# A hybrid attention, mLSTM and expert layer: 64 more frames by fetched expert rows, one-hots moved to ScalarE

## The chip, the cores and the metric

The kernel runs on one core of a Trainium2 chip. The metric is the device time of one execution in microseconds (us), as a median of several runs. The engines are TensorE (PE in the profile, its weight loads PEld), VectorE (DVE), ScalarE (ACT), GpSimd (POOL) and SyncE (SP), which only issues transfers. Each engine works through its own list of instructions in order and waits on semaphores.

## The reference

One layer over 512 prompt frames and 32 sample frames of 1024 numbers: attention and an mLSTM, merged and added to the stream, then a retrieval of experts, which is where the change lies. Cut to that part:

```python
q = (xb @ wq).reshape(nb, 8, 2, 64)                      # 8 heads, two halves
s = jnp.einsum('nhpd,hpkd->nhpk', q, sub_keys)           # 128 keys for each half
sv, si = lax.top_k(s, 16)
cand = sv[:, :, 0, :, None] + sv[:, :, 1, None, :]       # 16 x 16 sums
fv, fi = lax.top_k(cand.reshape(nb, 8, 256), 16)
eidx = ...                                               # expert = 128 * i + j
g = jax.nn.softmax(fv, axis=-1)
act = jax.nn.gelu(jnp.einsum('nhkd,nd->nhk', expert_u[eidx], xb))
out = jnp.einsum('nhk,nhkd->nd', g * act, expert_v[eidx])
```

So every frame picks 8 x 16 = 128 of 16384 experts, multiplies its vector with their u rows, and adds their v rows with weights. All is float32.

## The kernel before

After the first part (projections, attention, mLSTM, merge, the queries) come two long stages over all 16384 experts in 128 blocks of 128.

**The u stage** (`search`, steps n = 0 to 128). In step n TensorE multiplies u block n with the N = 448 dense columns (three prompt tiles of 128 frames and half of a fourth): `Hidden.product`, 24 products of 448 columns, high and low parts of each float32. For it VectorE transposes block n + 2 (L1286) and subtracts the high part of block n + 1 (`split_low`, L1298), ScalarE rounds the high part (`split_high`, L1293) and takes the gelu (L1314), and SyncE loads u blocks and stores the gelus into `hidden` in DRAM.

Beside this the same steps search: VectorE sorts scores in *pieces* (`sort`, about two dozen per tile of 128 frames), five tiles in the order sample, 3, 0, 1, 2. Where a tile's picks are known, `routing` builds for each frame (column) a 128 x 128 matrix of weights: GpSimd makes a one-hot of i (`first`, L1531), VectorE a one-hot of j times the weight (`second`, L1749), TensorE multiplies the two (`route`, L1573), ScalarE copies the result into `dense` (L1618), SyncE stores groups of 16 columns. Four columns are a *batch*.

The sample frames and the other half of tile 3 are not dense. For them GpSimd fetches rows: `Gathered.fetch` (L1224) gathers 128 u rows, one per partition, by an index column, into one of RING = 3 slots, and VectorE multiplies and sums them with the frames' vectors (`dot`, L1234). There are ALL = PICKS + MORE = 32 + 64 = 96 such row sets. Which step holds which piece, batch, row product and fetch is fixed by a table, `Plan`, from assumed costs.

**Between the stages** SyncE loads four v blocks and reads the first octet (8 blocks) of `hidden` and of `routing` back, then all engines pass the end of the block.

**The v stage** (`experts`). In step n TensorE multiplies v block n (high and low, 24 products of 448 columns, L1857) with the weighted gelus; ScalarE rounds v and hidden (L1803, L1808), VectorE weighs block n + 1 (L1823) and subtracts both low parts (L1828, L1830). SyncE loads v blocks four ahead and every eighth step an octet of `hidden` and `routing`. The row sets are fetched again, from v (L1224), and VectorE adds them with their weights (`Gathered.add`, L1256):

```python
if n >= 8 and n % 5 != 0 and (n - 8) * 4 // 5 < ALL:
    gathered.add(dve, added[0])
```

and after the loop `while added[0] < ALL`. A fetch waits until the addition three rows earlier is done. `finish` transposes the sums back, adds the gathered part through a small matmul, norms and stores.

## Time and profile before

| | us |
|---|---|
| median of 3 runs | 2234.74 (2233.45 to 2236.0) |
| the profiled execution | 2222.59 |
| its span, first to last instruction | 2220.9 |
| u stage, steps 0 to 127 | 738 to 1535 |
| between the stages | 1535 to 1557.5 |
| v stage | 1557.5 to 2202 |

The profile is one execution. Windows give, for a stretch, how long each engine was busy and how many instructions it had; the step borders in the u stage are where ScalarE ends the gelu of steps 13, 44, 81, 122 and 127 (about 811, 987, 1211, 1506 and 1535 us). A group's mean duration can be longer than its busy time divided by its count, since instructions overlap.

### The profile page before, as it was taken

The page shows a single profiled execution, that of the slowest core. Times are in us where ns is not written, and L with a number is a line of the kernel's source. Part 1 is how long each engine was busy: PE and PEld are TensorE (multiplying, and loading weights), DVE is VectorE, ACT ScalarE, POOL GpSimd, SP SyncE. Part 2 cuts the span into 40 slices and gives each one's busy share as a digit, 9 for nine tenths or more (in the row PEclk, how much of TensorE's full clock was granted, in tenths as well). Part 3 has the DMA queues.
Part 4 walks back from the last instruction along what each step waited for, and adds up shares of the span by engine and source line. Part 5 has one row for each costly group of instructions (what it writes and reads, how often), then busy time and mean ns, then how long its engine had stood idle before and what let it go on. Part 6 is the DMA issues. An engine that isn't in the chain of part 4 may idle for free. (4 is left out here: it accounts for less than half of the span.)

```text
span 2220.9 us, 31537 instructions
## 1 busy us (share of the span) xinstructions
PE 2015.3 (91%) x11629; PEld 1831.1 (82%) x11629; DVE 1401.9 (63%) x2930; ACT 712.6 (32%) x1108; POOL 774.8 (35%) x780
## 2 busy tenths in 40 slices
PE   7299979997888999999999998986999999999997
PEld 6297868887887888998989887875888888888996
DVE  2014453434522699999999997873566666666666
ACT  4012112334223333443444443332323222222333
POOL 4142413322313001634666789984011111111110
PEclk9699999998998999999999999998999999999999
DMA  6431252225314467786777779888788978879873
GB/s 148 73 82 39 53 137 84 78 83 179 109 34 102 110 179 199 216 236 190 230 215 226 222 228 268 262 265 258 230 264 277 300 256 279 290 252 302 279 256 107
DMA packets 304430, 421.67 MB, mean 190 GB/s; under 512 B 32085, under 2 KB 248661, under 8 KB 300693
## 3 DMA queue, kind: packets, MB, share of 16 engines
q1 hardware_dynamic: 276628, 318.98, 48.9%
q0 software_dynamic: 27648, 100.68, 14.7%
q8 instruction: 93, 1.52, 0.3%
q14 instruction: 61, 0.49, 0.1%
HBM read 346.43 MB, written 72.42 MB: 189 GB/s over the span
## 5 line engine op out<-in xcount | busy, mean ns | idle before, releaser
L1306 PE MATMUL ps<-x_high,uT_high 128*128 128x448 f32 x1024 | 385.6, 377 | 27.3 <-DVE uT_low L1298 27.0
L1857 PE MATMUL ps<-hid_high,v_high 128*128 128x448 f32 x1024 | 376.8, 368 | 35.0 <-DVE hid_low L1830 35.0
L1306 PE MATMUL ps<-x_high,uT_low 128*128 128x448 f32 x1024 | 377.5, 369 | 0.0
L1306 PE MATMUL ps<-x_low,uT_high 128*128 128x448 f32 x1024 | 377.2, 368 | 0.0
L1857 PE MATMUL ps<-hid_low,v_high 128*128 128x448 f32 x1024 | 375.8, 367 | 0.0
L1857 PE MATMUL ps<-hid_high,v_low 128*128 128x448 f32 x1024 | 375.7, 367 | 0.0
L1531 POOL TENSOR_SCALAR area<-iota_row,chosen 128x128 f32<-128x128 f32 x448 | 349.7, 793 | 1.9
L1828 DVE TENSOR_TENSOR v_low<-area,v_high 128x1024 fp32r<-128x1024 f32 x128 | 156.8, 1225 | 234.5 <-ACT v_high L1803 234.5
L1224 POOL DMA_INDIRECT gathered_rows<-in_peer_v_dram,gathered_index x96 | 96.6, 1006 | 562.9 <-DVE gathered_acc L1256 483.6
L1803 ACT CAST v_high<-area 128x1024 fp32r<-128x1024 f32 x128 | 134.1, 1048 | 450.6 <-PE ps L1857 371.1
L1857 PEld LDWEIGHTS ps<-hid_high,v_high 128*128 128x128 f32 x1024 | 192.9, 188 | 55.9 <-DVE v_low L1828 38.4
L1306 PEld LDWEIGHTS ps<-x_high,uT_high 128*128 128x128 f32 x1024 | 195.5, 191 | 47.7 <-DVE uT_low L1298 32.8
L1224 POOL DMA_INDIRECT gathered_rows<-in_peer_u_dram,gathered_index x96 | 112.6, 1173 | 328.5 <-DVE gathered_rows L1234 253.6
L359 PE MATMUL ps<-xnT_high,w_high 128*128 128x272 f32 x576 | 175.8, 305 | 41.8 <-POOL w_low L468 40.7
L1314 ACT ACTIVATE gelu_out<-ps 128x448 f32<-128x448 f32 x128 | 69.6, 544 | 440.3 <-PE ps L1306 440.3
L1306 PEld LDWEIGHTS ps<-x_high,uT_low 128*128 128x128 f32 x1024 | 195.0, 190 | 15.1
L1306 PEld LDWEIGHTS ps<-x_low,uT_high 128*128 128x128 f32 x1024 | 195.4, 191 | 14.2
L1857 PEld LDWEIGHTS ps<-hid_high,v_low 128*128 128x128 f32 x1024 | 192.9, 188 | 16.9
L1857 PEld LDWEIGHTS ps<-hid_low,v_high 128*128 128x128 f32 x1024 | 192.9, 188 | 16.6
L1298 DVE TENSOR_TENSOR uT_low<-u_turned,uT_high 128x1024 fp32r<-128x1024 f32 x128 | 154.0, 1203 | 56.9 <-ACT uT_high L1293 56.7
L359 PE MATMUL ps<-xnT_high,w_low 128*128 128x272 f32 x576 | 169.2, 294 | 0.0
L359 PE MATMUL ps<-xnT_low,w_high 128*128 128x272 f32 x576 | 169.2, 294 | 0.0
(287 smaller groups left out, 3714.5 us busy)
## 6 DMA issues: line engine op xcount, KB each, us to landing
u_nat<-in_peer_u_dram SPq DMA_DIRECT2D x512, 128.0 KB, 4.3
area<-in_peer_v_dram SPq DMA_DIRECT2D x128, 512.0 KB, 5.4
hidden<-gelu_out SPq DMA_DIRECT2D x128, 224.0 KB, 2.9
routing<-dense SPq DMA_DIRECT2D x28, 1024.0 KB, 5.8
w_raw<-in_w_in_dram SPq DMA_DIRECT2D x44, 512.0 KB, 4.0
area<-hidden SPq DMA_DIRECT2D x8, 1792.0 KB, 9.0
area<-routing SPq DMA_DIRECT2D x8, 1792.0 KB, 16.8
gelu_in<-hidden SPq DMA_DIRECT2D x8, 1792.0 KB, 9.6
```

The lines of the kernel that those rows point to most:

```text
L359: ins = nc.tensor.matmul(pe_out, a(kk), b(kk), start=(kk == 0 and p == 0), stop=(kk == KD - 1 and p == 2))
L1224: self.nc.gpsimd.indirect_dma_start(self.rows[:, m % RING, :], None, table[0], bass.IndirectOffsetOnAxis(ap=self.index[:, m % ALL:m % ALL ...
L1298: self.nc.vector.tensor_tensor(self.low[:, n % 2], self.u_turned[:, n % 2], self.high[:, n % 2], ALU.subtract).then_inc(self.low_done, 1)
L1306: ins = self.nc.tensor.matmul(self.k.ps[:, b, 0:N], w[:, b, kk, :], x[:, kk, 0:N], start=(kk == 0 and p == 0), stop=(kk == KD - 1 and p == 2))
L1314: self.nc.scalar.activation(self.out[:, b, :], self.k.ps[:, b, 0:N], ACT.Gelu).then_inc(self.gelu_done, 1)
L1531: ins = nc.gpsimd.tensor_scalar(first[:, b % AREAS, f, :], iota[:, :], chosen[:, 0, c:c + 1], None, ALU.is_equal)
L1803: nc.scalar.copy(v_high[:, n % 2, :], v_nat[:, n % V, :]).then_inc(v_high_done, 1)
L1828: nc.vector.tensor_tensor(v_low[:, n % 2, :], v_nat[:, n % V, :], v_high[:, n % 2, :], ALU.subtract).then_inc(v_low_done, 1)
L1857: ins = nc.tensor.matmul(ps[:, kk, 0:N], v[:, b, kk * P:(kk + 1) * P], h[:, b, :], start=(n == 0 and p == 0), stop=(n == P - 1 and p == 2))
```

## The change

All of tile 3 is now taken out of the dense columns: `HALVED` is 0, N = 384, and the row sets are 32 + 128 = 160 (MORE = 128, each filling 128 partitions with tile 3's 128 frames). Batches fall from 112 to 96. The second one-hot moves from VectorE to ScalarE, as two activations per column, d = |iota - j| into a new buffer `apart`, then relu(w - 2 d), which is the weight w at j and 0 elsewhere. The table is made anew: the sort is planned quicker, row products are spread evenly over steps 14 to 124 (before 0.6 per step until the sort's end, then 1.6). The first octet of `hidden` and that of 22 of the 24 groups of `routing` are read back in step 122 of the u stage, the last two groups after it, and the areas for v blocks and routing change places. The loop of additions in the v stage is not touched.

What the table gives (a count of its entries, before / after):

| steps | sorting pieces | batches | row products | fetches |
|---|---|---|---|---|
| 0 to 13 | 16 / 17 | 0 / 0 | 0 / 0 | 3 / 3 |
| 14 to 44 | 31 / 37 | 16 / 0 | 18 / 44 | 17 / 42 |
| 45 to 81 | 35 / 41 | 40 / 44 | 22 / 53 | 23 / 54 |
| 82 to 122 | 13 / 0 | 55 / 51 | 53 / 60 | 51 / 60 |
| 123 to 128 | 0 / 0 | 1 / 1 | 3 / 3 | 2 / 1 |

The core of the diff:

```diff
-HALVED = P // 2
+FETCHED = P
+SETS = P // FETCHED
+HALVED = P - FETCHED
 N = 3 * P + HALVED
@@
-MORE = PH * TOPK // 2
+LATE = 2
+AHEAD_LOADS = 64 if HALVED else 48
+MORE = PH * TOPK // SETS
@@
-        k.v_nat = k.area0.rearrange("p (v d) -> p v d", v=4)
+        k.v_nat = k.area2.rearrange("p (v d) -> p v d", v=4)
@@ class Plan
-                    credit += 2.6 if n < 24 else 2.0
+                    credit += 2.8 if n < 24 else 2.4
@@
-                credit += min(2.0, max(1.0, rest / max(1.0, 124.0 - n)))
+                credit += min(2.0, max(0.9, rest / max(1.0, 124.0 - n)))
@@
+        self.ahead = max(n for n, l in self.routing.items() if BATCHES - LATE * GRP // FEW - 1 in l) + 5
@@
-                credit += 0.6 if n < self.final[-1] else 1.6
+                credit += ALL / (124.0 - self.final[0] - 8)
@@ search, SyncE
+                if n == plan.ahead:
+                    sp.wait_ge(pick_done, NT - 1)
+                    sp.wait_ge(s_out, 1 + 2 * (NT - 1))
+                    sp.dma_start(k.gelu_in[0], k.gelu_dram[0:OCT].rearrange("a j n -> j a n")).then_inc(k.in_loaded[0], 16)
+                    for s in range(2):
+                        sp.wait_ge(group_stored[s], 16 * (NGRP - LATE) // 2)
+                    load_routing(sp, 0, 3 * P // GRP - LATE)
@@
-            sp.wait_ge(pick_done, NT - 1)
+            sp.wait_ge(routed, BATCHES)
             for n in range(4):
                 sp.dma_start(k.v_nat[:, n, :], peer_v[0, n * P:(n + 1) * P, :]).then_inc(k.v_loaded[n], 16)
+            for s in range(2):
+                sp.wait_ge(group_stored[s], 16 * NGRP // 2)
+            load_routing(sp, 3 * P // GRP - LATE, 3 * P // GRP)
@@ search, ScalarE
+                for b in plan.routing.get(n, []):
+                    act.wait_ge(pick_out, turns(plan.turned_for(b)))
+                    after(act, second_ready, b - 1)
+                    for f in range(FEW):
+                        c = plan.column(b) + f
+                        ins = nc.scalar.activation(apart[:, b % 2, f, :], iota[:, :], ACT.Abs, bias=chosen[:, 1, c:c + 1])
+                    ins.then_inc(apart_done, 1)
@@
-                    nc.scalar.copy(dense[:, i % 2, :, at:at + FEW].rearrange("p i n -> p n i"),
-                                   ps[:, 6 + b % 2, :].rearrange("p (n i) -> p n i", n=FEW)).then_inc(batch_out, 1)
+                    nc.scalar.copy(dense[:, i % 2, :, at:at + FEW], ps[:, 6 + b % 2, :].rearrange("p (n i) -> p i n", n=FEW)).then_inc(batch_out, 1)
+                for b in plan.routing.get(n, []):
+                    act.wait_ge(apart_done, b + 1)
+                    after(act, routed, b - AREAS + 1)
+                    for f in range(FEW):
+                        c = plan.column(b) + f
+                        ins = nc.scalar.activation(second[:, b % AREAS, f, :], apart[:, b % 2, f, :], ACT.Relu, bias=chosen[:, 2, c:c + 1], scale=-2.0)
+                    ins.then_inc(second_ready, 1)
@@ search, VectorE
-                for b in plan.routing.get(n, []):
...
-                        ins = nc.vector.tensor_scalar(second[:, b % AREAS, f, :], iota[:, :], chosen[:, 1, c:c + 1], chosen[:, 2, c:c + 1],
-                                                      ALU.is_equal, ALU.mult)
```

How instructions stand now on three engines. VectorE at the end of the v stage (`gathered_acc` is the sum of the fetched rows, `acc` the dense one), before:

```order
L1823 TENSOR_TENSOR gelu_in<-gelu_in,routing_in 128x448
L1828 TENSOR_TENSOR v_low<-area,v_high 128x1024
L1830 TENSOR_TENSOR hid_low<-gelu_in,hid_high 128x448
L1256 SCALAR_TENSOR_TENSOR gathered_acc<-gathered_rows,gathered_weight,gathered_acc 128x1024
L1828 TENSOR_TENSOR v_low<-area,v_high 128x1024
L1830 TENSOR_TENSOR hid_low<-gelu_in,hid_high 128x448
L1256 SCALAR_TENSOR_TENSOR gathered_acc<-gathered_rows,gathered_weight,gathered_acc 128x1024
L1847 COPY acc<-ps 128x448 x4
```

and after:

```order
L1854 TENSOR_TENSOR gelu_in<-gelu_in,routing_in 128x384
L1859 TENSOR_TENSOR v_low<-area,v_high 128x1024
L1861 TENSOR_TENSOR hid_low<-gelu_in,hid_high 128x384
L1261 SCALAR_TENSOR_TENSOR gathered_acc<-gathered_rows,gathered_weight,gathered_acc 128x1024
L1859 TENSOR_TENSOR v_low<-area,v_high 128x1024
L1861 TENSOR_TENSOR hid_low<-gelu_in,hid_high 128x384
L1261 SCALAR_TENSOR_TENSOR gathered_acc<-gathered_rows,gathered_weight,gathered_acc 128x1024 x65
L1878 COPY acc<-ps 128x384 x4
```

The 64 new additions all stand behind the last step's low parts, 65 in a row.

ScalarE in the u stage, steps with one and with two batches (`area` is the buffer of `second`), before:

```order
L1293 CAST uT_high<-u_turned 128x1024
L1618 COPY dense<-ps 128x4x128 x2
L1314 ACTIVATE gelu_out<-ps 128x448
L1293 CAST uT_high<-u_turned 128x1024
L1618 COPY dense<-ps 128x4x128
L1314 ACTIVATE gelu_out<-ps 128x448
```

and after:

```order
L1298 CAST uT_high<-u_turned 128x1024
L1644 ACTIVATE apart<-iota_row,chosen 128x128 x8
L1651 COPY dense<-ps 128x128x4
L1657 ACTIVATE area<-apart,chosen 128x128 x8
L1319 ACTIVATE gelu_out<-ps 128x384
L1298 CAST uT_high<-u_turned 128x1024
```

Eight activations per batch have come between the high part and the gelu.

SyncE's transfers from the end of the u stage to the v stage, before:

```order
L1279 DMA u_nat<-in_peer_u_dram 32x4x256 x4
L1318 DMA hidden<-gelu_out 128x448 x3
L1507 DMA routing<-dense 128x2048
L1318 DMA hidden<-gelu_out 128x448 x2
L1512 DMA area<-in_peer_v_dram 128x1024 x4
L1515 DMA area<-hidden 128x8x448
L1518 DMA area<-routing 128x28x128
```

and after, from step 122 on:

```order
L1529 DMA area<-hidden 128x8x384
L1498 DMA area<-routing 128x22x128
L1284 DMA u_nat<-in_peer_u_dram 32x4x256 x4
L1323 DMA hidden<-gelu_out 128x384
L1524 DMA routing<-dense 128x2048
L1284 DMA u_nat<-in_peer_u_dram 32x4x256 x4
L1323 DMA hidden<-gelu_out 128x384 x3
L1524 DMA routing<-dense 128x2048
L1323 DMA hidden<-gelu_out 128x384 x2
L1538 DMA area<-in_peer_v_dram 128x1024 x4
L1498 DMA area<-routing 128x2x128
```

Of the read back only two groups of `routing` are left behind the last store; the rest stands ahead of the last two u blocks.

## Rows read from the trace of the kernel before

**Rows 1.** The page: busy us and share of each engine.

```profile
PE 2015.3 (91%) x11629; PEld 1831.1 (82%) x11629; DVE 1401.9 (63%) x2930; ACT 712.6 (32%) x1108; POOL 774.8 (35%) x780
```

**Rows 2.** Windows: length, busy PE, PEld, DVE, ACT, POOL (instructions), granted clock, DMA share, GB/s.

```profile
738.00:813.00 75.00, 74.20 (x395) 67.62 (x396) 65.43 (x213) 28.16 (x36) 3.02 (x3) 1.00 0.64 172
813.00:985.00 172.00, 167.13 (x910) 154.04 (x909) 169.92 (x469) 69.89 (x87) 62.77 (x81) 1.00 0.73 206
985.00:1212.00 227.00, 221.26 (x1242) 205.00 (x1241) 224.87 (x601) 96.65 (x119) 131.46 (x178) 1.00 0.77 219
1212.00:1506.00 294.00, 264.00 (x1420) 243.36 (x1419) 252.72 (x521) 117.72 (x141) 253.03 (x272) 0.96 0.85 246
1506.00:1535.00 29.00, 27.86 (x150) 25.40 (x148) 14.20 (x21) 10.83 (x15) 15.82 (x14) 1.00 0.67 221
1535.00:1557.50 22.50, 0.05 (x1) 0.08 (x1) 3.29 (x6) 3.07 (x5) 0.00 (x0) 0.57 1.03 337
1557.50:2202.00 644.50, 631.97 (x3072) 577.56 (x3072) 406.24 (x480) 192.95 (x256) 92.75 (x93) 1.00 0.80 260
```

**Rows 3.** Groups on VectorE, 738 to 1212 us: count, busy us, mean ns, idle before.

```profile
L1286 DVE STREAM_TRANSPOSE u_turned<-u_nat 128x1024 uint32<-128x1024 uint32 x82 | 101.9, 1242 | 4.0 <-issue 1.9 <-DMA u_nat<-in_peer_u_dram 0.9
L1298 DVE TENSOR_TENSOR uT_low<-u_turned,uT_high 128x1024 fp32r<-128x1024 f32 x81 | 96.8, 1195 | 6.6 <-ACT uT_high L1293 6.4
L1749 DVE TENSOR_SCALAR area<-iota_row,chosen 128x128 f32<-128x128 f32 x220 | 66.6, 369 | 0.0
L1234 DVE SCALAR_TENSOR_TENSOR gathered_rows<-gathered_rows,gathered_x 128x1024 f32<-128x1024 f32 x40 | 48.9, 1223 | 1.1
```

**Rows 4.** The same on GpSimd and VectorE, 1212 to 1506 us.

```profile
L1531 POOL TENSOR_SCALAR area<-iota_row,chosen 128x128 f32<-128x128 f32 x220 | 190.0, 876 | 1.2
...
L1224 POOL DMA_INDIRECT gathered_rows<-in_peer_u_dram,gathered_index x52 | 64.7, 1245 | 41.8 <-DVE gathered_rows L1234 20.4 <-PE ps L1573 12.8 <-issue 8.6
...
L1749 DVE TENSOR_SCALAR area<-iota_row,chosen 128x128 f32<-128x128 f32 x224 | 69.9, 394 | 0.0
```

**Rows 5.** Timeline (start us, us, instruction), GpSimd then VectorE, 1400 to 1445 us.

```profile
1404.51 2.37 POOL L1531 TENSOR_SCALAR area<-iota_row,chosen 128x128 f32<-128x128 f32 x4
...
1415.32 4.83 POOL L1531 TENSOR_SCALAR area<-iota_row,chosen 128x128 f32<-128x128 f32 x8
...
1430.05 4.30 POOL L1531 TENSOR_SCALAR area<-iota_row,chosen 128x128 f32<-128x128 f32 x4
...
1403.60 1.39 DVE L1749 TENSOR_SCALAR area<-iota_row,chosen 128x128 f32<-128x128 f32 x4
...
1421.03 1.23 DVE L1234 SCALAR_TENSOR_TENSOR gathered_rows<-gathered_rows,gathered_x 128x1024 f32<-128x1024 f32 x1 [5.41 <-DMA gathered_rows<-in_peer_u_dram,gathered_index]
...
1430.43 1.21 DVE L1234 SCALAR_TENSOR_TENSOR gathered_rows<-gathered_rows,gathered_x 128x1024 f32<-128x1024 f32 x1
```

**Rows 6.** Windows of one line's products: 448 columns (L1857), then 272 (L1421).

```profile
1604.00:1643.00 39.00, 39.00 (x194) 36.15 (x193) 1.00 0.88 282
...
700.00:734.00 34.00, 34.00 (x272) 34.00 (x272) 1.00 0.00 1
```

**Rows 7.** Late in the v stage: addition, next fetch, line L1256, landings.

```profile
2170.14 1.28 DVE L1256 SCALAR_TENSOR_TENSOR gathered_acc<-gathered_rows,gathered_weight,gathered_acc 128x1024 f32<-128x1024 f32 x1
...
2172.22 0.93 POOL L1224 DMA_INDIRECT gathered_rows<-in_peer_v_dram,gathered_index  x1 [3.93 <-DVE gathered_acc L1256]
...
L1256 DVE SCALAR_TENSOR_TENSOR gathered_acc<-gathered_rows,gathered_weight,gathered_acc x94: 1276/1277/1282, 1601.5 to 2194.5; 128x1024 f32<-128x1024 f32 x94
...
DMA to landing us min/median/max: 4.1/5.7/9.4
```

**Rows 8.** Group on ScalarE, activations of 128 columns with a scale per partition.

```profile
L199 ACT ACTIVATE x_high<-ps,g 128x128 fp32r<-128x128 f32 x32 | 8.7, 418 | 3.6 <-DMA g_row<-in_norm_g_dram 3.6
```

**Rows 9.** Timeline of VectorE at the start of the v stage.

```profile
1554.47 1.16 DVE L1823 TENSOR_TENSOR area<-area 128x448 f32<-128x448 f32 x2 [19.04 <-DMA area<-routing]
```

**Rows 10.** The chain that ended last: start us, us, what.

```profile
2202.30 3.68 PE ps L1888 x32
```

60 lines of the change are left out of this document (31 added, 29 removed).

## The prediction, made before the changed kernel was run

> **What bounds the kernel now.** TensorE is busy 91% of the span, VectorE 63% [rows 1], so the question is stage by stage. I read the table of windows first, cut at the steps of the u stage. The v stage (1557.5 to 2202 us) is TensorE's: 632.0 of 644.5 us busy, while VectorE has 406 and the DMA engines a share of 0.80 [rows 2]. The u stage (738 to 1535 us) has two owners. In steps 0 to 81 it is VectorE: 169.9 of 172 and 224.9 of 227 us, with TensorE close behind [rows 2]. In steps 82 to 122 VectorE falls to 252.7 of 294 us, TensorE to 264.0, and GpSimd rises to 253.0, the rest of its time being short waits between issues and for slots [rows 2, 4]. Between the stages TensorE stands still for 22.5 us [rows 2], because the first routing read back lands 19.0 us after VectorE is free [rows 9].
>
> Check of prices on VectorE: transpose 101.9/82 = 1.24 us, low part 96.8/81 = 1.20, row product 48.9/40 plus 0.08 for reading the accumulator = 1.30, a second one-hot 66.6/220 = 0.303 [rows 3]. VectorE is busy 65.4 + 169.9 + 224.9 = 460.2 us from 738 to 1212 [rows 2]; less these groups 142.8 us are left for 82 sorting pieces, 1.74 each. With the plan's counts these prices give 172 and 228 us for steps 14 to 44 and 45 to 81, where the trace has 172 and 227 [rows 2]. So I use them for the new counts.
>
> **The u stage, stretch by stretch** (counts from the table in the section on the change).
> Steps 0 to 13: 75 us now [rows 2]. TensorE alone needs 14 x 24 x 0.202 = 68 us for its products, afterwards 59; VectorE 14 x 2.44 + 17 x 1.74 = 64. About 70: -5 (bounds -9 to 0).
> Steps 14 to 44: VectorE 31 x 2.44 + 44 x 1.30 + 37 x 1.74 = 197, with 1% idle as now 199 against 172: **+27** (20 to 32). Nothing is taken off here, since few one-hots stood in this stretch; the 26 more row products are all on the path.
> Steps 45 to 81: VectorE 37 x 2.44 + 53 x 1.30 + 41 x 1.74 = 230, against 227, although 160 one-hots (48 us) left it: the even table puts 31 more row products here. GpSimd does 176 one-hots and 54 fetches instead of 160 and 23, some 200 us, so the two meet more often: 236, **+9** (+3 to +25).
> Steps 82 to 122: GpSimd's. It now spends 190.0/220 = 0.864 us on a one-hot and 64.7/52 = 1.244 on a fetch [rows 4]. Why 0.864 is to be seen in single groups: 8 one-hots took 4.83 us (0.60 each) in a stretch in which VectorE stood mostly idle, 4 took 4.30 us while VectorE multiplied rows, and 4 took 2.37 us beside VectorE's own one-hots [rows 5]. So the low parts and row products slow GpSimd, the moved one-hots hardly do. After: 204 x 0.864 = 176, 60 x 1.244 = 75, and of today's 41 us idle some 29 stay: 280, **-14**. Bounds: 292 with all idle kept, 192 with every one-hot at 0.60, fetches at 0.93 and 13 us idle.
> Steps 123 to 127: 29 us; shorter products save 3, but the early read back (3.0 MB of copies ahead of the last two u blocks on SyncE's queue, where the store and load issues stand behind it) may cost 6: +3 (-6 to +10).
> Sum for the stage: **+20**.
>
> ScalarE gets 8 activations of 128 columns per batch. Nearest row: 32 such in 8.7 us, 0.272 each in a run, 0.418 by its mean [rows 8]. Steps 82 to 122: 117.7 us now [rows 2], + 51 x 8 x 0.272 = 111, less 6 for fewer copies and columns: 222 of 280. Hidden. At 0.418 it would be 282.
>
> **Between the stages.** What is left after the last product: SyncE issues four v blocks, then the read back of two groups. From the landing to the first v product it takes 3.0 us (1554.47 to 1557.5) [rows 2, 9]; v blocks and the small copy should land some 9 us after the last gelu: 12 instead of 22.5, **-10** (-15 to 0).
>
> **The v stage.** A 448-column product takes 39/193 = 0.202 us, a 272-column one 34/271 = 0.1255 [rows 6], so 0.435 ns a column and 64 columns are worth 27.8 ns. 3072 x 0.0278 = 85.6 us. The waits at each octet's read back (644.5 - 632 = 12.5 us) grow, as three steps of cover shrink from 14.5 to 12.5 us: +8. **-78** (-86 to -50). VectorE, busy 406 us for the same 128 steps and 96 additions, needs 3.2 us a step, which still fits in 4.2.
>
> **The tail, the term that decides.** The loop over the v blocks has room for 96 additions, as before; the table's rows are now 160. The order shows it: after the last low part VectorE has 65 additions in a row, where it had one. Each fetched row sits in one of three slots. A slot's round: the addition 1.28 us, then 0.80 us until GpSimd starts the next fetch (2171.42 to 2172.22), then its landing, 4.1 us at the least and 5.7 in the middle [rows 7]. With the DMA engines otherwise empty I take 4.3: 6.38/3 = 2.13 us per row. Three rows are there already: 3 x 1.28 + 62 x 2.13 = 136 us. Some 6 us of it lie beside the last product (the last addition starts at 2194.5 us now, with the stage's end near 2201). So **+130** behind TensorE's end; 65 x 1.28 - 6 = 77 if only VectorE counted, 159 with a landing of 5.7.
> The final stage: four copies out of PSUM now stand behind the additions (+2), 8 transposes of 32 fall away (-1 of 3.68 us [rows 10]), and TensorE comes out of some 130 us of rest: in the 22.5 us between the stages its granted clock averaged 0.57 [rows 2], so transposes at its lower level would add 3. **+4** (+1 to +8).
>
> **Sum:** 20 - 10 - 78 + 130 + 4 = +66. The profiled execution took 2222.6 us (span 2220.9) and lies 12.1 below the median of the runs, so I predict 2234.7 + 66 = **2300.7 us**, 2.9% slower.
>
> **Rivals.**
> 1. *ScalarE becomes the bound of steps 45 to 122.* For it: 0.418 us an activation, and split, copy and gelu queue behind it in one order; the low part waits for the split. Against: in the row they ran at 0.272. Price: 248 instead of 236 and 282 plus the waits that GpSimd's 280 no longer covers, some 300: +32, 2333.
> The Trainium skill (ScalarE: Activation LUTs, Rules for kernel authors) says to use VectorE, not ScalarE, for relu-like work, and budgets about 0.3 us plus 0.83 ns an element for an activation, 0.41 here, an estimate; the row's 0.418 mean agrees, its 0.272 in a run doesn't. By the page the sum would be this rival's.
> 2. *The tail's fetches land as slowly as in the loop*, 5.7 us: +29, 2330. For it: that is the median; against: the other traffic has ended.
> 3. *VectorE's one-hots did block GpSimd.* Then 69.9 us of them in steps 82 to 122 [rows 4] times GpSimd's busy share 0.86 fall away, 60 us: 2241, still 0.3% slower. Against: the group of 2.37 us in rows 5. The Trainium skill (SBUF — State Buffer, Who interferes with whom) has this rule: a VectorE instruction in a two-port mode, or with two SBUF inputs, locks GpSimd out of a shared port for its whole length. The second half fits rows 5; for the first, no row here shows a block.
> 4. *Faster.* GpSimd loses all its stalls in steps 82 to 122, because row products, paced evenly, fall between its one-hots: 192 instead of 280 us, 2213, or 1.0% faster. It decides once that stretch drops under 214 us. VectorE's 178 us there would allow it; against it speaks that a busy GpSimd has no gaps to meet them in.
> 5. *The change doesn't do what it says between the stages*: v blocks wait for the last one-hots' room, the last group is stored late, and the gap stays at 22.5 us: 2311.
> A DMA bound in the v stage I rule out: 0.80 x 644.5 = 516 us of work now [rows 2], a little less with fewer columns, against 567 us.
>
> **How the numbers follow.** Forecast 0.56, rival 1 0.13, rival 2 0.12, rival 3 0.09, rival 4 0.05, rival 5 0.05. The forecast's own bounds add up to some 35 us either way. 2243 to 2352 leaves out rival 4, rival 3's lower half and the upper ends, about 2 in 10. Within 0.2% (about what a measurement of this kernel can tell from no change) lies only a sliver between rivals 3 and 4: 0.03; faster 0.05, slower 0.92.
>
> **What would show it.** Right: 64 or more additions after the last v product, 2.0 to 2.3 us apart, GpSimd waiting for each; v products 0.174 us apart and the stage from first to last product near 567 us; a gap of 10 to 14 us; steps 14 to 44 in about 199 us at a full VectorE; GpSimd's one-hots still near 0.86 us late in the u stage. Wrong: additions inside the loop or 1.3 us apart; one-hots near 0.6 us; ScalarE busy over 95% of steps 45 to 122; a u stage under 750 us.

## The result: 5.3% slower

The changed kernel took 2351.6 us (median of 4 runs, 2350.7 to 2357.6) beside 2235.2 us for the kernel before (median of 4, 2233.5 to 2236.0): a ratio of 1.0528, 95% interval 1.0509 to 1.0546. The sign was as predicted, the size was not: +66 us was forecast, +116 measured by the medians, and between the two profiled executions (2222.6 and 2350.7 us) it is +128. The time lies at the very end of the range, 0.4 us inside 2352; by the ratio, on the 2234.7 us that the forecast started from, it would be 2352.7, just outside.

The busy line of the page, then the windows of the changed kernel, cut at the same steps as before (columns as in rows 2; u products start at 742, v products at 1577.5, the last of them ends at 2177.6):

```profile
PE 1887.6 (80%) x11490; PEld 1780.3 (76%) x11490; DVE 1419.0 (60%) x2674; ACT 862.7 (37%) x1862; POOL 931.1 (40%) x844
```

```profile
742.00:811.00 69.00, 66.19 (x391) 63.13 (x386) 63.70 (x213) 26.56 (x36) 3.02 (x3) 0.98 0.66 175
811.00:1005.00 194.00, 153.75 (x795) 144.82 (x795) 192.11 (x470) 55.39 (x75) 57.04 (x42) 0.92 0.82 226
1005.00:1260.00 255.00, 214.00 (x1259) 204.13 (x1259) 239.49 (x600) 184.95 (x480) 228.30 (x224) 0.96 0.89 256
1260.00:1528.00 268.00, 234.40 (x1392) 225.57 (x1393) 169.92 (x205) 202.81 (x543) 249.43 (x262) 0.97 0.97 277
1528.00:1565.00 37.00, 28.07 (x149) 27.04 (x148) 15.08 (x17) 10.73 (x22) 15.41 (x18) 0.91 0.82 265
1565.00:1577.50 12.50, 0.12 (x1) 0.15 (x1) 3.22 (x6) 3.39 (x6) 0.00 (x0) 0.65 0.89 312
1577.50:2177.60 600.10, 560.52 (x3072) 556.46 (x3072) 388.83 (x478) 185.48 (x256) 99.31 (x98) 0.95 0.81 269
2177.60:2330.00 152.40, 0.81 (x5) 0.72 (x5) 81.76 (x66) 0.11 (x1) 62.67 (x60) 0.51 0.70 212
2330.00:2349.00 19.00, 7.69 (x30) 4.91 (x28) 13.21 (x20) 7.38 (x16) 0.00 (x0) 0.68 0.40 145
```

TensorE has 128 us less to do than in [rows 1] and ends 128 us later. Against [rows 2], stretch by stretch:

| stretch | before | after | difference | forecast |
|---|---|---|---|---|
| up to the first u product | 738 | 742 | +4 | 0 |
| steps 0 to 13 | 75 | 69 | -6 | -5 |
| steps 14 to 44 | 172 | 194 | +22 | +27 |
| steps 45 to 81 | 227 | 255 | +28 | +9 |
| steps 82 to 122 | 294 | 268 | -26 | -14 |
| steps 123 to 127 | 29 | 37 | +8 | +3 |
| between the stages | 22.5 | 12.5 | -10 | -10 |
| v stage | 644.5 | 600.1 | -44 | -78 |
| tail | - | 152.4 | +152 | +130 |
| finish | 19 | 19 | 0 | +4 |

(The copies out of PSUM are in the tail's row.) The differences sum to +128. Three rows carry the miss: the v stage (34 us), the tail (22) and steps 45 to 81 (19). The other rows came out 13 us better than forecast in sum, most of it in steps 82 to 122; without that luck the total would lie further off.

**The tail** stands as foreseen: VectorE alone, waiting for a landing before 58 of 62 additions, with TensorE at its lower clock level (0.51). First VectorE's additions from 2180 to 2326 us (L1261: count, ns min/median/max, first and last start; then what ended its idle time: us, times):

```profile
L1261 DVE SCALAR_TENSOR_TENSOR gathered_acc<-gathered_rows,gathered_weight,gathered_acc x62: 1283/1285/1348, 2178.9 to 2325.9; 128x1024 f32<-128x1024 f32 x62
...
  DMA gathered_rows<-in_peer_v_dram,gathered_index: 70.4, 58
```

Then the landings of GpSimd's fetches (line L1229) in the same window:

```profile
DMA to landing us min/median/max: 4.1/5.1/5.9
```

The first and the last of the 62 additions start 147.0 us apart, 61 rounds of 2.41 us each; the forecast had 2.13.

**The v stage.** Inside an octet a step takes 24 x 0.174 us, as forecast. The rest is at the octets' borders. A stretch of ScalarE's and of TensorE's timeline at one of them (start us, us, instruction, [idle before it <- what ended it]):

```profile
1690.47 1.05 ACT L1834 CAST v_high<-area 128x1024 fp32r<-128x1024 f32 x1 [2.70 <-PE ps L1888]
...
1698.85 1.04 ACT L1834 CAST v_high<-area 128x1024 fp32r<-128x1024 f32 x1 [6.91 <-DMA area<-in_peer_v_dram]
```

```profile
1701.76 0.46 PE L1888 MATMUL ps<-hid_high,v_high 128*128 128x384 f32 x1 [3.06 <-DVE hid_low L1861]
...
1705.66 0.33 PE L1888 MATMUL ps<-hid_low,v_high 128*128 128x384 f32 x1
```

It isn't the octet's data that is late: it is the v tile. The split of a v tile usually waits for a product (2.70 us), at the border for the tile's own transfer (6.91). And after the pause TensorE's products come 0.32 us apart for 3.5 us, at the lower of its two clock levels, before they are 0.17 apart again: a mean granted clock of 0.95 for the stage where it was 1.00 [rows 2]. So the 65 us by which the stage is longer than its products at 0.174 us (535 us) are 39.6 us of standing still and 25.5 us of products at the lower level. What stands in front of the tile is seen on SyncE's queue (issues; then the size of one half of an octet's read-back and its median us to landing in the v stage):

```profile
1719.36 0.58 SPq L1814 DMA_DIRECT2D routing_in<-routing  x1
1719.99 11.29 SPq L1820 DMA_DIRECT2D area<-in_peer_v_dram  x4
```

```profile
routing_in<-routing SPq DMA_DIRECT2D x7, 1536.0 KB, 15.8
```

3.1 MB are issued at once, they take 16 us, and the v tiles behind them have four slots, 3 steps of 4.2 us, as their cover. SyncE also waits before each octet's read, for the buffer to come free (for hid_low, 60.0 us in 14 times, 4.3 us at the most), and holds the next v tile's issue back by that; this isn't enough for a pause, since it is the same 60.0 us in 14 times in the two kernels below in which TensorE doesn't pause (split and no_gather_v).

**The u stage.** Groups of the changed kernel on GpSimd (L1555 one-hots, L1229 fetches), VectorE (row products) and ScalarE (the moved one-hots), steps 45 to 81 (1005 to 1260 us):

```profile
L1555 POOL TENSOR_SCALAR area<-iota_row,chosen 128x128 f32<-128x128 f32 x171 | 161.8, 959 | 1.2
...
L1239 DVE SCALAR_TENSOR_TENSOR gathered_rows<-gathered_rows,gathered_x 128x1024 f32<-128x1024 f32 x54 | 68.1, 1276 | 14.7 <-DMA gathered_rows<-in_peer_u_dram,gathered_index 13.7
L1229 POOL DMA_INDIRECT gathered_rows<-in_peer_u_dram,gathered_index x53 | 66.5, 1254 | 25.8 <-DVE gathered_rows L1239 14.1 <-issue 9.7 <-PE ps L1597 2.1
...
L1657 ACT ACTIVATE area<-apart,chosen 128x128 f32<-128x128 f32 x176 | 55.6, 396 | 0.1
...
L1597 PE MATMUL ps<-area 128*128 128x128 f32 x336 | 47.5, 285 | 28.5 <-POOL area L1555 28.4
```

The same group of one-hots in the kernel before, steps 45 to 81 (985 to 1212 us):

```profile
L1531 POOL TENSOR_SCALAR area<-iota_row,chosen 128x128 f32<-128x128 f32 x156 | 108.3, 707 | 0.5
```

TensorE stands still for 41 us of the 255: 28.4 us wait for GpSimd's one-hots, which cost 108.3/156 = 0.694 us before and cost 161.8/171 = 0.946 now, and 12.2 us for VectorE's low part, VectorE being busy 239.5 us. ScalarE's activations are 55.6/176 = 0.316 us each and hide.

### The profile page after: what moved, and what is told of

It is laid out like the page before. It is cut to its first block and busy times, and to the rows that moved or that the text cites. A ratio compares the mean times of both kernels' runs of the same rounds, so it can differ in the third digit from the quotient of the medians.

```text
span 2348.8 us, 32076 instructions
## 1 busy us (share of the span) xinstructions
PE 1887.6 (80%) x11490; PEld 1780.3 (76%) x11490; DVE 1419.0 (60%) x2674; ACT 862.7 (37%) x1862; POOL 931.1 (40%) x844
## 5 line engine op out<-in xcount | busy, mean ns | idle before, releaser
L1311 PE MATMUL ps<-x_high,uT_high 128*128 128x384 f32 x1024 | 371.1, 362 | 68.0 <-DVE uT_low L1303 67.7
L1229 POOL DMA_INDIRECT gathered_rows<-in_peer_v_dram,gathered_index x160 | 165.8, 1036 | 615.7 <-DVE gathered_acc L1261 539.7
L1888 PE MATMUL ps<-hid_high,v_high 128*128 128x384 f32 x1024 | 354.6, 346 | 52.2 <-DVE hid_low L1861 52.2
L1311 PE MATMUL ps<-x_low,uT_high 128*128 128x384 f32 x1024 | 357.7, 349 | 0.0
L1311 PE MATMUL ps<-x_high,uT_low 128*128 128x384 f32 x1024 | 356.4, 348 | 0.0
L1888 PE MATMUL ps<-hid_low,v_high 128*128 128x384 f32 x1024 | 352.4, 344 | 0.0
L1888 PE MATMUL ps<-hid_high,v_low 128*128 128x384 f32 x1024 | 352.0, 344 | 0.0
L1555 POOL TENSOR_SCALAR area<-iota_row,chosen 128x128 f32<-128x128 f32 x384 | 347.3, 917 | 2.6
L1229 POOL DMA_INDIRECT gathered_rows<-in_peer_u_dram,gathered_index x160 | 202.1, 1263 | 258.4 <-DVE gathered_rows L1239 173.4
L1239 DVE SCALAR_TENSOR_TENSOR gathered_rows<-gathered_rows,gathered_x 128x1024 f32<-128x1024 f32 x160 | 199.1, 1256 | 116.0 <-DMA gathered_rows<-in_peer_u_dram,gathered_index 113.5
L1261 DVE SCALAR_TENSOR_TENSOR gathered_acc<-gathered_rows,gathered_weight,gathered_acc 128x1024 f32<-128x1024 f32 x158 | 202.6, 1282 | 71.2 <-DMA gathered_rows<-in_peer_v_dram,gathered_index 70.4
```

Of the source, the lines that this page charges most:

```text
L1229: self.nc.gpsimd.indirect_dma_start(self.rows[:, m % RING, :], None, table[0], bass.IndirectOffsetOnAxis(ap=self.index[:, m % ALL:m % ALL ...
L1239: self.nc.vector.scalar_tensor_tensor(out=row, in0=row, scalar=1.0, in1=self.x[:, 0 if m < PICKS else 1, :], op0=ALU.mult, op1=ALU.mult, a ...
L1261: ins = self.nc.vector.scalar_tensor_tensor(out=acc, in0=row, scalar=w, in1=acc, op0=ALU.mult, op1=ALU.add)
L1311: ins = self.nc.tensor.matmul(self.k.ps[:, b, 0:N], w[:, b, kk, :], x[:, kk, 0:N], start=(kk == 0 and p == 0), stop=(kk == KD - 1 and p == 2))
L1555: ins = nc.gpsimd.tensor_scalar(first[:, b % AREAS, f, :], iota[:, :], chosen[:, 0, c:c + 1], None, ALU.is_equal)
L1888: ins = nc.tensor.matmul(ps[:, kk, 0:N], v[:, b, kk * P:(kk + 1) * P], h[:, b, :], start=(n == 0 and p == 0), stop=(n == P - 1 and p == 2))
```

## The experiments

Fifteen kernels ran, in four groups; each group shared its runs of the kernel before, whose median moved a little from group to group, so kernels of different groups are compared by their ratios. Stage lengths come from the profiled executions.

| kernel | us | before | ratio (95%) |
|---|---|---|---|
| the changed kernel | 2351.6 | 2235.2 | 1.0528 (1.0509 to 1.0546) |
| spread | 2246.1 | 2227.0 | 1.0086 (1.0060 to 1.0112) |
| ring6 | 2298.9 | 2227.0 | 1.0324 (1.0297 to 1.0351) |
| spread_ring6 | 2262.9 | 2227.0 | 1.0157 (1.0127 to 1.0186) |
| tail_no_fetch | 2286.0 | 2227.0 | 1.0283 (1.0246 to 1.0321) |
| spread_split | 2189.5 | 2226.5 | 0.9833 (0.9808 to 0.9858) |
| split | 2285.6 | 2226.5 | 1.0257 (1.0228 to 1.0286) |
| no_gather_v | 2141.6 | 2226.5 | 0.9612 (0.9578 to 0.9645) |
| half_tile | 2179.5 | 2226.5 | 0.9776 (0.9750 to 0.9803) |
| half_split | 2162.6 | 2225.6 | 0.9713 (0.9682 to 0.9743) |
| half_second_on_vector | 2225.4 | 2225.6 | 1.0001 (0.9983 to 1.0020) |
| half_table_before | 2202.7 | 2225.6 | 0.9905 (0.9877 to 0.9934) |
| no_row_products | 2198.2 | 2225.6 | 0.9865 (0.9824 to 0.9906) |
| products_no_fetch | 2273.5 | 2222.9 | 1.0220 (1.0193 to 1.0247) |
| fetch_no_products | 2239.7 | 2222.9 | 1.0073 (1.0046 to 1.0100) |
| second_on_vector | 2380.7 | 2222.9 | 1.0708 (1.0680 to 1.0736) |

### The tail

**spread**: all additions inside the loop.

```
-                if n >= 8 and n % 5 != 0 and (n - 8) * 4 // 5 < ALL:
+                while n >= 8 and added[0] < min(ALL, (n - 7) * ALL // 120):
                     gathered.add(dve, added[0])
```

> The changed kernel with all 160 additions of fetched rows inside the v loop (4 in 3 steps from step 8 on) and none after it. Theory (the 65 additions behind the last product cost 150 us because each waits for a landing of 5.1 us shared by 3 slots, and nothing else is left to do there): the stretch from the last product to the finish shrinks from 150 us to under 10 us; the v stage grows by 34 MB of row traffic at the 270 to 310 GB/s of this stage, 10 to 35 us; VectorE would be busy some 472 of 620 us there. 2351.6 - 145 + 25 = 2230 us, between 2205 and 2260. Rival (the DMA engines or VectorE are full in the v stage, so the additions only change their place): the v stage grows by 100 us or more and the time stays above 2300 us.

**ring6**: six slots for the rows of the v stage, each with its own semaphore.

```
+RING_V = 6
+    def v_slot(self, m):
+        s = m % RING_V
+        if s < RING:
+            r = (ALL + s) % RING
+            return self.rows[:, r, :], self.fetched[r], 16 * (len(range(r, ALL, RING)) + m // RING_V + 1)
+        return self.more_rows[:, s - RING, :], self.more_fetched[s - RING], 16 * (m // RING_V + 1)
```

> The changed kernel with 6 row slots instead of 3 in the v stage, nothing moved: 65 additions still stand behind the loop. Theory (a row there costs (1.28 + 0.80 + 5.1)/3 = 2.4 us because of the three slots): with six it would be 1.2 us by the landing, so VectorE's own 1.28 us sets the pace: tail 83 to 90 us instead of 150, 2351.6 - 63 = 2289 us (2275 to 2300). Rival (the row is paced by the DMA engines, 0.5 MB at 217 GB/s = 2.4 us): the landing doubles to some 11 us, the tail stays near 150 us and the time near 2350 us.

**spread_ring6**: both.

> Both edits: all additions in the loop, six slots. Theory (inside the loop an addition has 3.1 us of its own and three slots are nearly enough): within 10 us of the kernel with the even spread alone, some 2225 us (2200 to 2255). Rival (in the v stage VectorE loses its time at the octet borders to rows that have not landed): 20 us or more below the even spread alone.

**tail_no_fetch**: GpSimd's loop ends at row 95, later additions use what is there.

```
-            for m in range(RING, ALL):
+            for m in range(RING, 95):
                 gathered.fetch(pool, ALL + m)
```

> The changed kernel in which the rows of the last 65 additions are not fetched; the additions use the rows that are there (so their part of the output is left out). Theory: the tail is 65 x 1.28 = 83 us, up to 88, of VectorE alone, and the v stage stays within 5 us: 2351.6 - 65 = 2287 us (2280 to 2295). Rival (VectorE's addition itself is what costs 2.4 us there, for instance by the chain of each on the one before): tail stays near 150 us.

Windows of the v stage or of the tail, in the order spread (v stage), ring6 (tail), spread_ring6 (v stage), tail_no_fetch (tail):

```profile
1576.00:2220.00 644.00, 563.33 (x3072) 555.29 (x3072) 466.28 (x544) 186.16 (x256) 207.58 (x157) 0.94 0.89 301
```

```profile
2190.00:2280.00 90.00, 0.00 (x0) 0.00 (x0) 74.19 (x59) 0.00 (x0) 68.54 (x55) 0.51 0.92 334
```

```profile
1584.20:2244.50 660.30, 563.90 (x3072) 559.71 (x3072) 466.07 (x543) 185.57 (x256) 199.20 (x154) 0.91 0.86 293
```

```profile
2172.00:2255.00 83.00, 0.00 (x0) 0.00 (x0) 74.76 (x60) 0.00 (x0) 0.00 (x0) 0.50 0.00 0
```

Without fetches the tail is 60 additions in 83 us; with six slots 59 in 90 us, the DMA engines now 0.92 busy at 334 GB/s; with three it was 62 in 147 us. So the three slots paced it, as the prediction's formula has it ((1.28 + 0.80 + 5.1)/3 = 2.39 us), and at three slots the row isn't tied to what the DMA engines can do; with six they are near 0.92, and VectorE still waits. The spread removes the tail wholly. But it gives 44 us back in the v stage, where 25 were expected: TensorE's waits for hid_low there go from 52.2 to 92.4 us (some 12 us of each lie before the first product), and six slots make them 109.0, not fewer: with the even spread they cost 16.8 us, which neither theory put to that run had. With three slots VectorE waits 30.8 us for rows that have not landed, with six not at all; what grows instead is ScalarE's wait for v tiles, from 145.9 us to 154.9, in fewer and longer pauses. Why is not settled; the rows are then fetched earlier and in closer company with the octets' reads, but no run holds the two apart.

### The v stage

**spread_split** and **split**: the octet's read-back in four pieces over four steps, with and without the even spread.

```
-                if n % OCT == 2 and n // OCT + 1 < P // OCT:
-                    load_oct(n // OCT + 1)
+                q, i = n // OCT + 1, n % OCT - 2
+                if i in range(PIECES) and 1 < q < P // OCT:
+                    if i == 0:
+                        after(sp, hid_low_done, OCT * (q - 1))
+                    load_piece(q, i)
```

> All additions in the loop (as in the run before) and, besides, each octet's read-back of hidden values and routing (3.1 MB) issued in four pieces over four steps instead of at once. Theory (at each octet the next v tiles stand behind 3.1 MB in the same DMA queue and land 12 us and more after their issue, while a step is now 4.2 us and the four v slots cover 12.6 us; 14 borders x some 6 us): PE's waits at the octet borders go from 92 to under 50 us, v stage 644 to 595 us (580 to 615), time 2246 - 45 = 2201 us (2185 to 2222). Rival (the DMA engines as a whole are full at 0.89 busy and 301 GB/s, whatever the order): the v stage stays at 635 us or more, time 2237 to 2250 us.

> The changed kernel with the octet read-back in four pieces and nothing else. Theory: PE's border waits go from 52 to under 20 us, v stage 600 to 565 us (555 to 575), tail unchanged at 150 us: some 2316 us (2305 to 2328) where the changed kernel has 2351. Rival (DMA as a whole): v stage 590 us or more, time above 2335 us.

**no_gather_v**: no row after the third is fetched or added in the v stage.

```
-            for m in range(RING, ALL):
-                gathered.fetch(pool, ALL + m)
+            pass
...
-                if n >= 8 and n % 5 != 0 and (n - 8) * 4 // 5 < ALL:
+                if n in (8, 9, 11):
```

> The changed kernel in which the v stage fetches only 3 of its 160 rows and adds only those (the rest of that part of the output is left out). Theory (v tiles behind the octet's read-back in one queue): the waits at the borders stay for the most part, since that queue's own 7.3 MB per octet keep their order: v stage 560 to 580 us, time 2351 - 150 - 30 = 2171 us. Rival (all transfers share one full resource): without 50 MB of rows the waits vanish, v stage 535 to 545 us, time 2140 us.

The v stage in split, spread_split and no_gather_v, from first to last product:

```profile
1578.70:2113.70 535.00, 534.95 (x3072) 534.67 (x3072) 390.21 (x478) 186.22 (x256) 91.54 (x98) 1.00 0.89 302
```

```profile
1577.30:2172.20 594.90, 555.93 (x3072) 543.18 (x3072) 464.98 (x543) 186.23 (x256) 220.33 (x157) 0.98 0.93 326
```

```profile
1584.30:2120.40 536.10, 536.02 (x3072) 534.89 (x3072) 279.23 (x387) 186.19 (x256) 0.00 (x0) 0.99 0.65 208
```

This is the clearest finding. The same bytes in the same queue, in smaller portions, and TensorE is busy 534.95 of 535.00 us at full clock: 600 to 535, 65 us, where I expected 35. The rival, that the DMA engines are full, falls for the changed kernel: they carry 302 GB/s here and carried 269 before. It is not settled once all rows are in the loop: spread_split is at 0.93 and 326 GB/s, and still 60 us above 535. The v tiles are hardly late there any more (ScalarE waits 11.2 us for them, 3 times). VectorE waits for rows, 58 times (us in all, times, the longest):

```profile
DVE gathered_acc L1261 <- DMA gathered_rows<-in_peer_v_dram,gathered_index: 80.6, 58, 3.5
```

With the median landing of 7.9 us that spread_split has, three slots give a row every (1.28 + 0.80 + 7.9)/3 = 3.33 us, and the loop asks for one every 3.13 (4 in 3 steps of 4.18 us): an estimate that would explain the waits by slots and landing together. Whether six slots would help once the reads are in pieces, or the DMA engines are full at 0.93, no run tells. My expectation of no_gather_v fell too: without the other traffic the 3.1 MB portion passes quickly enough (TensorE has no wait to speak of). So the border wait of the changed kernel needs both, a whole portion ahead of the v tile and row traffic beside it, and taking away either removes it.

### The size of the step, and the parts that came with it

**half_tile**: the changed kernel with 64 fetched columns, as the kernel before has (448 dense, 96 additions). **half_split**: the same with the four pieces.

```
-FETCHED = P
+FETCHED = P // 2
```

> Everything of the change but its size: 64 fetched columns as before (448 dense columns, 96 additions), with the weighted one-hot rows on ScalarE, the evened table and the early read-back. Theory (the loss of the change lies in the rows of the whole tile): v stage as before, 644 us; gap 12 instead of 22.5 us; u stage within 15 us of 797: 2220 us, between 2200 and 2240 beside 2227 to 2235 for the kernel before. Rival (the moved one-hots and the new table cost by themselves, since ScalarE's two activations and GpSimd end each routing batch later): u stage 820 us and more, time 2250 us or more.

> The change with 64 fetched columns (448 dense), as in the run before, and the octet read-back in four pieces. Theory (v tiles stand behind the octet's burst): the 26 us and more at the borders vanish, v stage 646 to 624 us (24 x 128 x 0.202 us = 620.5), 2179.5 - 22 = 2158 us (2150 to 2168). Rival (with 448 columns four slots cover the burst and the 26 us are the DMA engines at 0.81): v stage 640 us or more, 2172 to 2185 us.

**half_second_on_vector** takes the weighted one-hot rows back to VectorE, **half_table_before** the planner's rates back; **second_on_vector** is the first of these with the whole tile.

```
+                for b in plan.routing.get(n, []):
...
+                        ins = nc.vector.tensor_scalar(second[:, b % AREAS, f, :], iota[:, :], chosen[:, 1, c:c + 1], chosen[:, 2, c:c + 1],
+                                                      ALU.is_equal, ALU.mult)
```

```
-                    credit += 2.8 if n < 24 else 2.4
+                    credit += 2.6 if n < 24 else 2.0
...
-                credit += min(2.0, max(0.9, rest / max(1.0, 124.0 - n)))
+                credit += min(2.0, max(1.0, rest / max(1.0, 124.0 - n)))
...
-                credit += ALL / (124.0 - self.final[0] - 8)
+                credit += 0.6 if n < self.final[-1] else 1.6
```

> The change with 64 fetched columns and with the weighted one-hot rows back on VectorE (one operation each instead of two on ScalarE); table and early read-back stay changed. Theory (VectorE is what steps 82 to 122 waited for before, in its own time and in GpSimd's stalls): steps 82 to 122 go from 245 back to 270 to 295 us, time 2205 to 2230 us. Rival (the evened table alone made the stage PE-bound): within 8 us of 2179 us.

> The change with 64 fetched columns and the planner's rates of the kernel before; one-hot rows stay on ScalarE. Theory (moving the one-hots is what matters): within 12 us of 2179 us. Rival (the table matters as much: row products at 1.6 a step crowd VectorE and GpSimd behind step 82): steps 82 to 122 at 265 us or more, time 2200 us or more.

> The changed kernel (384 dense columns) with the weighted one-hot rows back on VectorE, nothing else. Theory (VectorE is short of time in the u stage, more so with 160 products; with 64 fetched columns the same edit cost 46 us): u stage 823 to 865 us or more, time 2390 to 2420 us. Rival (with the whole tile GpSimd decides, and one-hots of one operand on VectorE hardly disturb it): within 15 us of 2351 us.

Steps 14 to 44, 45 to 81 and 82 to 122 of half_tile with its v stage, then of half_second_on_vector the three stretches, of half_table_before the last two, of second_on_vector the middle one with its group of GpSimd's one-hots:

```profile
813.00:994.50 181.50, 172.30 (x928) 156.45 (x927) 176.21 (x442) 101.57 (x221) 84.14 (x89) 1.00 0.78 223
994.50:1218.70 224.20, 220.93 (x1257) 205.50 (x1255) 209.57 (x535) 185.70 (x480) 180.25 (x204) 1.00 0.85 247
1218.70:1464.00 245.30, 245.00 (x1394) 230.67 (x1395) 147.03 (x160) 203.85 (x543) 218.32 (x249) 1.00 0.90 259
1511.80:2158.30 646.50, 635.78 (x3072) 579.43 (x3072) 405.38 (x479) 192.84 (x256) 94.98 (x93) 0.99 0.80 260
```

```profile
820.60:1015.80 195.20, 175.76 (x928) 158.27 (x927) 192.11 (x506) 65.15 (x92) 76.05 (x89) 0.99 0.74 208
1015.80:1270.70 254.90, 232.63 (x1263) 212.74 (x1263) 252.97 (x707) 84.89 (x126) 161.18 (x206) 0.97 0.77 218
1270.70:1516.60 245.90, 244.72 (x1389) 229.88 (x1389) 209.28 (x369) 85.64 (x135) 213.17 (x246) 1.00 0.90 258
```

```profile
994.30:1212.50 218.20, 216.55 (x1226) 202.12 (x1226) 185.84 (x452) 170.87 (x441) 145.56 (x184) 1.00 0.79 224
1212.50:1492.10 279.60, 258.92 (x1430) 240.43 (x1429) 187.31 (x289) 218.88 (x584) 243.81 (x265) 0.98 0.91 266
```

```profile
1007.70:1291.00 283.30, 222.79 (x1259) 213.84 (x1259) 281.33 (x767) 84.59 (x125) 198.30 (x223) 0.93 0.82 227
```

```profile
L1555 POOL TENSOR_SCALAR area<-iota_row,chosen 128x128 f32<-128x128 f32 x170 | 123.7, 739 | 1.1
```

Taken together, everything in the change but its size is a gain: half_tile is 2.2% faster than the kernel before, 2179.5 us where I expected 2220 and at the least 2200, and its steps 82 to 122 are TensorE's alone (245.0 of 245.3 us). The whole tile is what costs: from half_tile's profile to the changed kernel's it is +171 us, made up of +67 in the u stage from step 14 on, -46 in the v stage, and +149 of tail (2177.7 to 2327.1).

The two helpers work in different places, and not where I had put them. All of these kernels have the early read-back and the new order of the copy into `dense`. With them and the even table, but without the move (half_second_on_vector), steps 82 to 122 fall from 294 to 246 us, and the gain is lost again in steps 14 to 81, where VectorE is full (192.1 of 195.2, 253.0 of 254.9 us): in all no change, 1.0001, the shorter gap included. The move to ScalarE relieves VectorE there, 195 to 181.5 and 255 to 224 us: 44 of the 46 us between the two kernels' medians. The move with the old table (half_table_before) brings 1.0%. My expectation of half_second_on_vector had the loss in steps 82 to 122; the total held, the place did not. In that of half_table_before the theory (the move is what matters, within 12 us of 2179) fell and the rival (the table matters as much) held: 279.6 us for steps 82 to 122, 2202.7 us in all. With the whole tile the move is worth 1.7% by the ratios (1.0708/1.0528), 27 us between the two profiled executions, and 28 us of it are in steps 45 to 81, where VectorE without the move is busy 281.3 of 283.3 us. The 2380.7 us of second_on_vector lie 9 us under the range that I gave, and the rival, within 15 us of 2351, fell.

half_split, at 0.9713, is the fastest kernel that computes the whole output. Its v stage:

```profile
1516.50:2142.00 625.50, 625.46 (x3072) 579.04 (x3072) 406.55 (x479) 193.12 (x256) 87.12 (x93) 1.00 0.82 268
```

### What a fetched row costs in the u stage

**no_row_products** leaves out the fetches and products of the u stage, **fetch_no_products** the products alone, **products_no_fetch** the fetches alone.

```
-        self.nc.vector.scalar_tensor_tensor(out=row, in0=row, scalar=1.0, in1=self.x[:, 0 if m < PICKS else 1, :], op0=ALU.mult, op1=ALU.mult,
-                                            accum_out=self.pre[:, m:m + 1]).then_inc(self.used, 1)
+        self.nc.vector.tensor_scalar(self.pre[:, m:m + 1], self.rows[:, m % RING, 0:1], 1.0, None, ALU.mult).then_inc(self.used, 1)
```

```
                 for m in plan.fetch.get(n, []):
-                    gathered.fetch(pool, m)
+                    if m < RING:
+                        gathered.fetch(pool, m)
```

> The changed kernel (384 dense columns) without the 160 fetches and row products of the u stage (a one-element operation stands for each; that part of the output is left out). Theory (in steps 45 to 122 GpSimd, with 1.25 us of issue for each fetch beside its one-hot rows, and VectorE with 1.25 us for each product decide): steps 45 to 81 from 255 to under 225 us, 82 to 122 from 268 to 225 to 245 us, 14 to 44 within 5 us of 194: 2351 - 60 = 2291 us (2270 to 2305). Rival (ScalarE's chain of Abs, Relu, copy and gelu within one step decides): the u stage within 15 us of 823 us, time above 2335 us.

> The changed kernel in which only 3 of the 160 rows of the u stage are fetched; all 160 row products run on VectorE, over the rows that lie there (times zero, so that part of the output is left out). Theory (VectorE's products with two operands cost twice: 1.25 us of its own each, and GpSimd's one-hot rows at 0.96 us instead of 0.79): most of the 150 us of the run without products stays, u stage 780 to 810 us, time 2310 to 2340 us. Rival (GpSimd's 1.25 us of issue per row is what PE waits for from step 45 on): u stage under 730 us, time under 2260 us.

> The changed kernel with all 160 rows of the u stage fetched, and a one-element operation in place of each row product (that part of the output is left out). Theory (the products on VectorE are most of it): u stage 700 to 740 us, time 2230 to 2270 us; one-hot rows on GpSimd 0.79 to 0.85 us. Rival (the issue on GpSimd and 84 MB more traffic are most of it): u stage 780 us or more, time above 2305 us.

The three stretches (14 to 44, 45 to 81, 82 to 122) of no_row_products, products_no_fetch and fetch_no_products, each followed by its group of GpSimd's one-hots from 850 to 1560 us:

```profile
812.00:966.00 154.00, 142.93 (x798) 136.09 (x798) 149.55 (x442) 53.94 (x74) 2.75 (x4) 0.98 0.52 147
966.00:1166.00 200.00, 197.17 (x1265) 195.91 (x1264) 174.24 (x529) 182.78 (x480) 138.49 (x180) 1.00 0.64 185
1166.00:1384.40 218.40, 218.35 (x1393) 218.13 (x1392) 110.47 (x149) 200.37 (x543) 145.87 (x202) 1.00 0.68 197
```

```profile
L1550 POOL TENSOR_SCALAR area<-iota_row,chosen 128x128 f32<-128x128 f32 x384 | 287.1, 765 | 362.3 <-ACT chosen L1633 230.9 <-PE ps L1592 131.4
```

```profile
814.70:1008.90 194.20, 153.86 (x795) 144.90 (x795) 192.30 (x471) 55.59 (x76) 3.85 (x4) 0.92 0.42 117
1008.90:1244.40 235.50, 207.83 (x1265) 202.40 (x1266) 233.53 (x599) 184.33 (x479) 165.21 (x177) 0.97 0.54 158
1244.40:1464.00 219.60, 218.47 (x1393) 218.25 (x1392) 175.34 (x210) 200.70 (x544) 197.73 (x205) 1.00 0.68 196
```

```profile
L1556 POOL TENSOR_SCALAR area<-iota_row,chosen 128x128 f32<-128x128 f32 x384 | 366.8, 975 | 311.5 <-ACT chosen L1639 220.8 <-PE ps L1598 90.6
```

```profile
808.20:967.80 159.60, 144.92 (x800) 138.20 (x801) 149.67 (x438) 54.68 (x76) 44.58 (x42) 0.97 1.01 273
967.80:1182.70 214.90, 201.53 (x1260) 197.57 (x1259) 177.77 (x539) 183.19 (x479) 180.14 (x226) 0.99 1.02 304
1182.70:1412.70 230.00, 223.54 (x1402) 220.49 (x1401) 105.95 (x144) 201.29 (x544) 203.62 (x266) 1.00 1.06 322
```

```profile
L1553 POOL TENSOR_SCALAR area<-iota_row,chosen 128x128 f32<-128x128 f32 x384 | 260.9, 693 | 2.6
```

Both halves cost, in different stretches. In steps 14 to 44 it is the product on VectorE: 194 us with it, fetched or not, 160 and 154 without. In steps 82 to 122 either half can go and most of the loss goes too (268 to 220 without fetches, to 230 without products, 218 without both). In 45 to 81 they share: 255, 235.5, 214.9, 200. There the run without fetches is VectorE's, busy 233.5 of 235.5 us, and takes what the prediction had for the changed kernel (236). The expectations of the last pair: products_no_fetch fell between its theory (2310 us or more) and its rival (under 2260) with 2273.5; fetch_no_products came into its theory's range (2230 to 2270) with 2239.7, though its one-hots, 0.693 us, were below the 0.79 to 0.85 expected. And no_row_products gained 153 us where I expected 60: 40 of the missing 93 lie in steps 14 to 44, which I had left untouched although the prediction had just shown them to be VectorE's.

The one-hots show the coupling: 0.765 us each on GpSimd with neither, 0.693 with fetches and no products, 0.975 with products and no fetches. It is VectorE's product that slows GpSimd, not GpSimd's own fetches. But the number of products isn't all of it. In steps 45 to 81 of second_on_vector, with the same 54 products planned, a one-hot took 123.7/170 = 0.728 us, in the changed kernel 0.946; and with 64 fetched columns it is 346.5/448 = 0.773 us with the weighted one-hots on VectorE (half_second_on_vector) and 377.5/448 = 0.843 with them on ScalarE (half_tile). So the move itself makes GpSimd's one-hots dearer, perhaps because VectorE then has more of its slowing work beside them and none of its harmless one-hots. That reason is not shown: no run separates it from an effect of ScalarE's activations.

## Point by point

*Steps 0 to 44, the gap, the moves to ScalarE:* right. VectorE at 192.1 of 194 us and 194 us for the stretch where 199 were worked out from its prices [rows 3]; 12.5 us between the stages where 12 stood, so rival 5 falls; ScalarE's activations at 0.316 us against 0.272 taken from [rows 8], with ScalarE busy 185 of 255 and 203 of 268 us: rival 1 falls. With the same activations no_row_products has TensorE busy 218.35 of 218.40 us in steps 82 to 122. The Trainium skill (ScalarE: Activation LUTs, Rules for kernel authors) budgets about 0.3 us and 0.83 ns an element for an activation, an estimate of 0.41 us here; the trace has 0.316 in a run and 396 ns as the mean of one instruction, so the 0.41 agrees with the latter and is too high for a run.

*Steps 45 to 81:* the step that failed is GpSimd's load, "some 200 us", which was to hide beside VectorE's 230. The prediction's own prices of [rows 4] don't give it: 176 x 0.864 + 54 x 1.244 = 219. The 200 stand for a one-hot at some 0.75 us. It was 228.3 us: 161.8 of one-hots at 0.946 and 66.5 of fetches. The stretch has 54 row products, and over the u stage the one-hot is 0.69 to 0.77 us where these are absent. The mechanism, row products of VectorE slowing GpSimd, was named; that a stretch with 31 more of them and without VectorE's own one-hots would have a dearer one-hot wasn't charged. VectorE's own 239.5 us where 230 were worked out are the smaller part.

*Steps 82 to 122:* forecast 280, measured 268, inside the bounds, but my picture of GpSimd's one-hots as the whole bound was too narrow: at 64 columns the even table makes it TensorE's, with the one-hots on VectorE (244.7 of 245.9 us) or on ScalarE. Rival 3, that VectorE's one-hots block GpSimd, falls: GpSimd's own one-hots didn't get quicker when they went, but slower, 0.773 to 0.843 us at 64 columns. The group of 2.37 us in [rows 5] was thin ground for saying so in advance, though: of it only 0.5 us lie beside VectorE's one-hots, which end at 1404.99 us, and VectorE then waits. The Trainium skill (SBUF — State Buffer, Who interferes with whom) has both VectorE's two-port modes and VectorE instructions with two SBUF inputs contend with GpSimd; the runs agree on the second (0.765 us without row products, 0.975 with 160) and show nothing of the first. Rival 4 fell as well: with 60 row products in the stretch GpSimd's one-hots stayed at 177.8/203 = 0.876 us.

*The v stage:* the products were right, 3072 in 535.0 us where 0.174 each makes 535. The step that failed, the largest of the three, is the waits at each octet's read-back, put at +8. The forecast of 567 us allowed 32 us above 535 for them and for slower products; it was 65. In half_tile these borders cost 646.5 - 625.5 = 21 us, in the changed kernel 600 - 535 = 65. The prediction had the cover shrink by 2 us, from 14.5 to 12.5; at some 14 borders this alone is 28 us, and it charged 8, and nothing for products at the lower clock. It didn't name what the cover is for. What was late was the v tile queued behind the read-back, with 12.6 us of cover against a landing of the portion of 15.8 us, and a pause also brought 3.5 us of products at the lower clock. Ruling out a DMA bound by its share of 0.80 was correct as a sum and no protection against an order within the queue.

*The tail:* the mechanism was right and the term was mis-sized: 2.41 us a row instead of 2.13, because the landing took 5.1 us in the middle with the DMA engines at 0.70, where I took 4.3, next to the minimum of the loop. 62 x 0.28 = 17 of the 22 us; the rest is the copies (1.9 us), which the forecast had in the final stage, and that a little less of it lay beside the last product. Rival 2, with 5.7, was 7 us too high where the forecast was 22 too low.

*The level:* the profiled execution of before lay 12 us under its median, that of after 0.9 us under its own, so 12 of the 62 us of difference between profiles don't appear between the medians.

## What to carry to other kernels

When steps get shorter, go through every queue for what stands in front of the transfer that each step needs: a large read issued at once is paid for by the small ones behind it, and cutting it into portions was worth 65 us here with not a byte less. When work is moved from dense columns to per-row work, count the new rows against every loop that has a fixed number of places for them; what doesn't fit runs alone at the end, at the pace of slots and landings. And test a change's parts one at a time: here the helpers brought 2.2%, the step they were made for took 7.7% away (1.0528/0.9776).
